# A two-layer hybrid decoder on one core: fp32r products for the bonus and the key norms, and a variance by eight squares on ScalarE

## The chip, the cores and the metric

The kernel runs on one core of a Trainium2 chip. The metric is the device time of one execution in microseconds (us). Before: 1105.77, 1109.89 and 1108.56 us, median 1108.56. Lower is better.

## The reference

Two layers over 256 tokens of width 1024, in float32. Each layer computes a sparse attention, an RWKV-7 recurrence and a gated sum of both, a layer norm, a gated feed-forward of width 2816 and a second layer norm. What bears on the change is the recurrence (16 heads of 64):

```
w = exp(-exp(-softplus(-(w0 + tanh(p_w) @ w2)) - 0.5))     # decay
kk = k * k_k;  kk = kk / max(norm(kk), 1e-12)              # per head
k = k * (1 + (a - 1) * k_a);  b = kk * a
state = state * w_t + (state @ -kk_t) b_t + v_t k_t ;  y_t = state @ r_t
y = (y - mean(y)) * rsqrt(var(y) + GN_EPS) * g_lnx + b_lnx  # per head
y = y + sum(r * k * r_k) * v                                # the bonus
return (y * g) @ w_ob
layer: x = LN(alpha * x + Wout(gA * attention + gB * rwkv));  x = LN(alpha * x + ConvGLU(x))
```

## The kernel before

The weights are streamed from HBM in tiles of 128x1024 fp32 through a ring. Each tile is split: ScalarE (ACT) casts it to fp32r (the high part), VectorE (DVE) subtracts that from the tile (the low part), and `product` (L768 to L773) makes high x high, high x low and low x high on TensorE (PE) into one PSUM bank, as three records. Most products are 128x256; those of `token_major`, the projections that end in a layer norm, are 128x512. An fp32 matmul of PE is two records.

A layer has four rounds (`GROUPS`), each with two blocks of 128 rows, that is 8 units of 64 (4 chunks of time, `NCH`, for each of two blocks). A unit is one (block, chunk) of two heads. A round r is written out by `wkv(r, fill)` on PE (L938): gram matrices, V and tokB turned, then five levels (`LEVELS`) which invert the triangular matrices, then four chunks c through which the state S goes: `Z{c}` (state times arc), `Q{c}`, `S{c}` (the new state, which DVE scales in L1938 and L1940), `y{c}`. Each `fill(n)` is a gap, into which `LEVEL_GAPS` and `CHUNK_GAPS` put a piece of the weight products that are due (the feed of the next round, gates, output projections); `LOGITS` is gap 3 (the attention's logits, L901, which wait for the copy tokB), `SQUARES` is gap 12. The order on every engine is written out by hand; DVE and ACT do their splits between by `mids_up_to` and `splits_up_to`. Engines wait for each other by counting semaphores (`dve_prep(r, "ss")` is the count at which that step of round r is done); no planner moves anything.

The next round's keys are made during the chunks (`prep_...(r + 1)`). The norm of kk: PE sums the squares (`ss`), POOL raises them to the power -1/2 (`head_norm`, L669), PE transposes the 128x8 result (`prep_rnT`, L861), DVE copies it (L1803), and PE spreads it over 128 rows by eight fp32 matmuls (`prep_rnx`, L869); in a layer's first round the same goes on before the round. The decay: DVE makes the cumulated sum `cum` (L1788) and, by a subtraction, the one before each token, `cp` (L1790); ACT exponentiates both (L1420, L1421).

The round's output y is summed by DVE at its end (`y_sum`) and centred by `y_center` (reduction L1951, scaling of the mean L1953, addition L1955); ACT squares it in level 1 of the next round (`y_square`, L1433), DVE sums the squares (`y_var`, L1960), POOL raises to the power -1/2 (L707), DVE scales (`y_scale`, L1964), PE turns it back, ACT applies gain and bias, POOL adds the bonus and multiplies by the gate (`y_out`, L677 and L679). The bonus itself is the matmul L885 in level 3; DVE multiplies it with V. For the last round of a layer the same steps stand behind one another at the layer's end, between the splits of the output projections, with the low half made by `yb_low` (L2407).

At a layer norm `token_major` makes four quarters of the tokens by columns; the last quarter's add (L2040) and statistics (L2043) are followed by the moments, the centring and a diagonal matrix that PE multiplies with (L809).

## Time and profile before

| | us |
|---|---|
| runs | 1105.77, 1109.89, 1108.56 |
| median | 1108.56 |
| the profiled execution's own time | 1107.22 |
| its span (first to last instruction) | 1105.4 |
| granted TensorE clock, mean over the span | 0.995 |

The profile is of one execution. The page gives busy time of each engine; the views are lists of waits (who was waited for, and how long), a timeline of one engine in a window, and windows with the busy time of every engine. A timeline row is: start, duration, engine and line, operation, output and inputs by name, shapes, how many records, and in brackets the idle time before it with the instruction that ended it. Records of one engine overlap in part, so the distance from start to start is what one costs.

### The profile page before, as it was taken

The numbers are of one execution on the slowest core, as the hardware profiler recorded it, in microseconds if no ns is written. First come the engines' busy times: TensorE is split into PE (matmuls) and PEld (weight loads), VectorE is DVE, ScalarE is ACT, GpSimd is POOL, SyncE is SP. The second block draws the span as 40 slices with busy tenths as digits, with TensorE's granted clock in tenths as the row PEclk, the third lists the DMA queues.
The fourth block names the chain that finished last, engine by engine and source line by source line (L and its number), as shares of the span: only waits on it lengthen the run. The fifth ranks groups of instructions, "written<-read, shape, count | busy, mean of one in ns | idle before, by whom it ended". The sixth has DMA issues, their size and how long they took to land. (4 is left out here: it accounts for less than half of the span.)

```text
span 1105.4 us, 31915 instructions
## 1 busy us (share of the span) xinstructions
PE 1077.7 (97%) x13568; PEld 977.2 (88%) x13568; DVE 802.7 (73%) x1471; ACT 569.6 (52%) x1008; POOL 72.2 (7%) x61
## 2 busy tenths in 40 slices
PE   8999999999999999999999999999999999999996
PEld 8878888888997999998898888888888979999885
DVE  3678787868676877774557887878876778777645
ACT  3653555555544555553246445555565445555531
POOL 0000010101001000000100000202011010000001
PEclk9999999999999999999999999999999999999998
DMA  8533232322564666566474323222326637566661
GB/s 302 166 102 118 72 101 80 95 90 89 191 229 135 211 190 189 186 200 197 134 236 142 121 88 98 89 86 81 98 64 229 210 128 226 189 185 189 210 188 56
DMA packets 45526, 165.58 MB, mean 150 GB/s; under 512 B 5168, under 2 KB 5424, under 8 KB 45136
## 3 DMA queue, kind: packets, MB, share of 16 engines
q1 hardware_dynamic: 42736, 154.03, 43.4%
q0 software_dynamic: 1504, 7.47, 2.2%
q8 instruction: 108, 1.77, 0.7%
q10 hardware_dynamic: 1152, 2.10, 0.6%
q14 instruction: 26, 0.21, 0.1%
HBM read 160.44 MB, written 3.15 MB: 148 GB/s over the span
## 5 line engine op out<-in xcount | busy, mean ns | idle before, releaser
L771 PE MATMUL ps<-x_tok_r,mid_hi 128*128 128x256 f32 x576 | 177.1, 307 | 0.5 <-DVE ring_r L1758 0.5
L773 PE MATMUL ps<-x_tok_r,ring_r 128*128 128x256 f32 x576 | 162.2, 282 | 0.0
L772 PE MATMUL ps<-yb_hi,mid_hi 128*128 128x256 f32 x576 | 162.1, 281 | 0.0
L1758 DVE TENSOR_TENSOR ring_r<-ring,mid_hi 128x1024 fp32r<-128x1024 f32 x80 | 97.2, 1216 | 31.1 <-ACT mid_hi L1342 31.0
L771 PEld LDWEIGHTS ps<-x_tok_r,mid_hi 128*128 128x128 f32 x576 | 108.5, 188 | 9.5 <-issue 1.4
L772 PEld LDWEIGHTS ps<-yb_hi,mid_hi 128*128 128x128 f32 x576 | 108.9, 189 | 0.7 <-issue 0.7
L773 PEld LDWEIGHTS ps<-x_tok_r,ring_r 128*128 128x128 f32 x576 | 108.9, 189 | 0.0
L1342 ACT CAST mid_hi<-ring 128x1024 fp32r<-128x1024 f32 x80 | 83.8, 1048 | 34.3 <-PE ps L773 26.6
L2021 DVE TENSOR_TENSOR rs_ks_r<-ring,tha_kkn_r 128x1024 fp32r<-128x1024 f32 x44 | 53.9, 1224 | 19.9 <-ACT tha_kkn_r L1394 19.7
L2021 DVE TENSOR_TENSOR vs_dC_r<-ring,b_k_r 128x1024 fp32r<-128x1024 f32 x44 | 53.7, 1220 | 17.6 <-ACT b_k_r L1394 17.6
L2021 DVE TENSOR_TENSOR X_Y_r<-ring,arc_r 128x1024 fp32r<-128x1024 f32 x42 | 51.3, 1222 | 19.8 <-ACT arc_r L1394 19.8
L2021 DVE TENSOR_TENSOR w_lo<-ring,w_hi 128x1024 fp32r<-128x1024 f32 x42 | 51.4, 1224 | 18.0 <-ACT w_hi L1394 17.9
L1394 ACT CAST tha_kkn_r<-ring 128x1024 fp32r<-128x1024 f32 x44 | 45.9, 1044 | 32.9 <-PE ps L773 32.9
L1394 ACT CAST arc_r<-ring 128x1024 fp32r<-128x1024 f32 x42 | 43.8, 1043 | 28.8 <-PE ps L773 19.6
L1394 ACT CAST b_k_r<-ring 128x1024 fp32r<-128x1024 f32 x44 | 45.9, 1043 | 20.1 <-PE ps L773 20.1
L772 PE MATMUL ps<-oT_r,tha_kkn_r 128*128 128x256 f32 x192 | 54.0, 281 | 0.0
L772 PE MATMUL ps<-oT_r,b_k_r 128*128 128x256 f32 x192 | 53.6, 279 | 0.0
L772 PE MATMUL ps<-oT_r,arc_r 128*128 128x256 f32 x192 | 53.6, 279 | 0.0
L772 PE MATMUL ps<-oT_r,w_hi 128*128 128x256 f32 x192 | 53.5, 279 | 0.0
L1394 ACT CAST w_hi<-ring 128x1024 fp32r<-128x1024 f32 x42 | 43.8, 1044 | 15.5 <-PE ps L773 15.2
L771 PE MATMUL ps<-xT_r,tha_kkn_r 128*128 128x256 f32 x176 | 49.9, 283 | 0.6 <-DVE oT_r L2103 0.6
L773 PE MATMUL ps<-xT_r,rs_ks_r 128*128 128x256 f32 x176 | 49.4, 281 | 0.0
(487 smaller groups left out, 3326.0 us busy)
## 6 DMA issues: line engine op xcount, KB each, us to landing
ring<-stream_dram SPq DMA_DIRECT2D x281, 512.0 KB, 3.7
lora_w<-lora_dram POOLq DMA_DIRECT2D x2, 1536.0 KB, 7.2
W_bt<-rpar_dram POOLq DMA_DIRECT2D x4, 512.0 KB, 5.1
kt_V<-rpar_dram POOLq DMA_DIRECT2D x4, 512.0 KB, 7.1
x_tok<-x_dram SPq DMA_DIRECT2D x2, 512.0 KB, 4.7
v_saved_dram<-vs_dC ACTq DMA_DIRECT2D x4, 256.0 KB, 4.5
x_tok<-x_dram SPq DMA_DIRECT2D x1, 1024.0 KB, 6.2
vf<-v_saved_dram ACTq DMA_DIRECT2D x4, 256.0 KB, 3.8
```

Source lines behind the costliest of these rows:

```text
L771: pe.matmul(dst, lh, rh, start=start, stop=False)
L772: pe.matmul(dst, lh, rl, start=False, stop=False)
L773: return pe.matmul(dst, ll, rh, start=False, stop=stop)
L1342: act.copy(mid_hi[m % NM][:, :], ring[:, n % RING, :]).then_inc(*act_mid.inc(l, m))
L1394: act.copy(w_hi[m % NS], ring[:, n % RING, :]).then_inc(*act_split.inc(l, m))
L1758: dve.tensor_tensor(rounded["ring"][:, k, :], ring[:, k, :], f32(mid_hi[m % NM][:, :]), ALU.subtract).then_inc(*dve_mid.inc(l, m))
L2021: dve.tensor_tensor(w_lo[m % NS], ring[:, n % RING, :], f32(w_hi[m % NS]), ALU.subtract).then_inc(*dve_split.inc(l, m))
```

## The change

1. The bonus matmul is made of two fp32r ones: `bonus_high` on ACT rounds the product r*k*r_k to fp32r, `bonus_low` on POOL subtracts that from it, and PE multiplies both with `bones_r`. `const`, `scratch` and `tmp` get fp32r views; POOL makes `bones_r` and `spread` once at the start.
2. The reciprocal norm is split by POOL in a high and a low part (`head_norm`), two transposes (`prep_rnT`, in the first chunk ahead of its fill) and one DVE copy bring both into 8 rows x 256, and two fp32r products spread them.
3. The decay up to a token and the one before it are two views of one tile, `d_ext`, that has 65 columns to a unit and ones in the first: one exponential in place of two, and `cp` isn't made.
4. The mean is made as before (`y_mean`), but y isn't centred then: at the next round's start ACT squares each of the 8 units with the negative mean as bias and the sum as second output (`y_square`), ahead of the copies of V and tokB; POOL scales, adds the epsilon and raises (`y_rstd`); DVE centres in level 1 (`y_sub_mean`). `y_var` is gone. At a layer's end the same steps stand in the old places, and `yb_low(1)` stands before one more split.
5. In the layer norms the last quarter is made in two eighths (`last_eighth`), in banks 5 and 7, and DVE adds them one by one (`added_last`).
6. The top-k's selection takes one DVE instruction instead of two; of a layer's first round `prep_pend` stands after `topk(1)`, and `prep_v` ahead of the splits.

The diff, cut to its core:

```diff
+        d_ext, dB, tmp = sb("d_ext", [P, NU * (CH + 1)]), sb("dB", [P, GB, T]), sb_or_parts("tmp", [P, GB, T])
+        dA = d_ext[:, 0:GB * T].rearrange("p (b t) -> p b t", b=GB)
+        d_unit = d_ext[:, :].rearrange("p (u s) -> p u s", s=CH + 1)
+        d_before, d_at, d_end = d_unit[:, :, 0:CH], d_unit[:, :, 1:CH + 1], d_unit[:, :, CH]
         gT = sb("gT", [P, GB, T])
         arcs = [sb_or_parts(f"arc{i}", [P, NU, 2, CH]) for i in range(2)]
...
-        rnT = ang[:, :, :, :].rearrange("p a t n -> p (a t n)")[0:8, 0:P]
+        ssm, rn, rn_parts = sb("ssm", [P, 8]), sb("rn", [P, 8]), sb_or_parts("rn_parts", [P, 16])
+        rnT = rounded["scratch"][0:8, 768:768 + T]
+        rn_hi, rn_lo = [rounded["rn_parts"][:, :].rearrange("p (t k j) -> p t k j", t=TT, k=2)[:, :, k, :] for k in range(2)]
+        rkk_hi, rkk_lo = rounded["scratch"][:, 1024:1536], rounded["tmp"][:, :, :].rearrange("p a b -> p (a b)")
+        bones_r = rounded["const"][:, CONST_AT["bones"]:CONST_AT["bones"] + P]
+        spread = rounded["const"][0:8, CONST_AT["rowsel"]:CONST_AT["rowsel"] + GB * P]
+        ln_tail = sb("ln_tail", [P, 24])
...
     pool.wait_ge(*dve_prep(r, "ss"))
     pool.tensor_tensor(rn[:, :], ssm[:, :], half[:, 0:8], ALU.pow).then_inc(*pool_prep.inc(r, "rn"))
+    whole = rn[:, :].rearrange("p (t j) -> p t j", t=TT)
+    pool.wait_ge(*pool_prep(r, "rn"))
+    pool.tensor_copy(rn_hi, whole).then_inc(*pool_prep.inc(r, "rn_hi"))
+    pool.wait_ge(*pool_prep(r, "rn_hi"))
+    pool.tensor_tensor(rn_lo, whole, f32(rn_hi), ALU.subtract).then_inc(*pool_prep.inc(r, "rn_lo"))
+def bonus_low(r):
+    pool.wait_ge(*act_rkk(r, "hi"))
+    if r % GROUPS:
+        pool.wait_ge(*dve_wkv(r, "X0"))
+    pool.tensor_tensor(rkk_lo, flat(tmp), f32(rkk_hi), ALU.subtract).then_inc(*pool_rkk.inc(r, "lo"))
+def y_rstd(r):
+    pool.wait_ge(*act_y(r, "sq"))
+    pool.tensor_scalar(g8[:, 3, :], g8[:, 2, :], 1.0 / N_R, GN_EPS, ALU.mult, ALU.add).then_inc(*pool_y.inc(r, "var"))
+    pool.wait_ge(*pool_y(r, "var"))
+    pool.tensor_tensor(g8[:, 4, :], g8[:, 3, :], half[:, 0:NU], ALU.pow
+                       ).then_inc(*pool_y.inc(r, "rstd"))
 def y_out(r):
...
+pool.wait_ge(inputs_in, 16 * 4)
+pool.tensor_copy(bones_r, C["bones"]).then_inc(exact, 1)
+pool.tensor_tensor(spread, C["rowsel"][0:8, 0:GB * P], C["rowsel"][0:8, GB * P:2 * GB * P], ALU.add).then_inc(exact, 1)
 for l in L2:
     if l:
         small_rows(l)
+        pool.wait_ge(*dve_dense(l - 1, ("up", FB - 1)))
+    pool.memset(d_unit[:, :, 0:1], 1.0).then_inc(chunk_ones, 1)
...
+        bonus_low(r)
+        if g:
+            y_rstd(r - 1)
+            y_out(r - 1)
         if g + 1 < GROUPS:
             head_norm(r + 1)
-        pool.wait_ge(*dve_y(r, "v8"))
-        pool.tensor_tensor(g8[:, 4, :], g8[:, 2, :], half[:, 0:NU], ALU.pow
-                           ).then_inc(*pool_y.inc(r, "rstd"))
-        if not last_round(r):
-            y_out(r)
+    y_rstd(GROUPS * l + GROUPS - 1)
     norm_rows(l, "A")
     norm_rsqrt(l, "A")
...
     pe.wait_ge(*act_prep(r, "kk2"))
     for b in range(GB):
         for t in range(TT):
-            j = 2 * (TT * b + t)
+            j = 2 * (GB * t + b)
             mm = pe.matmul(bank(4)[:, j:j + 2], tmp[:, b, t * P:t * P + P], C["hsel"], start=True, stop=True)
     mm.then_inc(*pe_prep.inc(r, "ss"))
 def prep_rnT(r):
-    pe.wait_ge(*pool_prep(r, "rn"))
-    pe.transpose(bank(4)[0:8, 128:256], rn[:, :], ident).then_inc(*pe_prep.inc(r, "rnT"))
+    pe.wait_ge(*pool_prep(r, "rn_lo"))
+    for t in range(TT):
+        mm = pe.transpose(bank(4)[0:8, P + t * P:2 * P + t * P], rn_parts[:, 8 * t:8 * t + 8], ident)
+    mm.then_inc(*pe_prep.inc(r, "rnT"))
 def prep_rnx(r):
     pe.wait_ge(*dve_prep(r, "rnT"))
+    pe.wait_ge(exact, 2)
     for b in range(GB):
-        for t in range(TT):
-            j = TT * b + t
-            mm = pe.matmul(tok(4)[:, b, t * P:t * P + P], C["rowsel"][0:8, j * P:j * P + P], rnT[:, :],
-                           start=True, stop=True)
+        mm = pe.matmul(tok(4)[:, b, :], spread[:, b * P:b * P + P], rnT, start=True, stop=True)
     mm.then_inc(*pe_prep.inc(r, "rnx"))
...
 def bonus(r):
     l, g = divmod(r, GROUPS)
-    pe.wait_ge(*dve_prep(r, "rkk"))
+    pe.wait_ge(*pool_rkk(r, "lo"))
     pe.wait_ge(*(act_y(r - 1, "yn") if g else dve_att(l, f"lh{g}")))
-    pe.matmul(bank(6), C["bones"], flat(tmp), start=True, stop=True).then_inc(*pe_bonus.inc(r, "bonus"))
+    pe.matmul(bank(6), bones_r, rkk_hi, start=True, stop=False)
+    pe.matmul(bank(6), bones_r, rkk_lo, start=False, stop=True).then_inc(*pe_bonus.inc(r, "bonus"))
 def out_gate(r):
...
             swapped(rkv64(c)[:, b, :], rk[:, u, :], Vc[:, u, :])
             mm = per_head(step64(3)[:, b, :], Y, Zs[:, b, :] if c else akV[:, u, :], u)
         mm.then_inc(*pe_wkv.inc(r, f"Q{c}"))
+        if g + 1 < GROUPS and c == 0:
+            prep_rnT(r + 1)
         fill(15 + 3 * c)
         if g + 1 < GROUPS and c == 0:
             prep_v(r + 1)
-            prep_rnT(r + 1)
         pe.wait_ge(*act_wkv(r, f"Q{c}"))
         for b, u in enumerate(bc(c)):
...
     def token_major(kind, n, lhs, wait, w_norm):
+        def last_eighth(i, j):
+            a = 512 + j * T
+            w = slot_parts(l, kind, i)
+            return product(bank(5 + 2 * j)[:, 0:T], [x[:, P:2 * P] for x in lhs(i)],
+                           [x[:, a:a + T] for x in w], i == 0, i == n - 1)
         def quarter(i, t, j):
             w = slot_parts(l, kind, i)
...
         for i in tail:
-            quarter(i, 1, 1).then_inc(slot_used, 1)
+            mm = last_eighth(i, 0)
+        mm.then_inc(*pe_x.inc(l, f"{w_norm}3"))
+        for i in tail:
+            last_eighth(i, 1).then_inc(slot_used, 1)
     token_major("out", KB, lambda i: (mix_hi[i], mix_lo[i]),
...
 def prep_exp(r):
     g = r % GROUPS
-    act.wait_ge(*dve_prep(r, "cp"))
-    act.activation(flat(dA), flat(dB), ACT.Exp, scale=-DECAY).then_inc(*act_prep.inc(r, "P"))
-    act.activation(flat(dC), flat(dC), ACT.Exp, scale=-DECAY).then_inc(*act_prep.inc(r, "Pp"))
+    act.wait_ge(*dve_prep(r, "cum"))
+    act.activation(d_at, by_unit(dB[:, :, :]), ACT.Exp, scale=-DECAY).then_inc(*act_prep.inc(r, "P"))
     act.activation(flat(dB), flat(dB), ACT.Exp, scale=DECAY).then_inc(*act_prep.inc(r, "iP"))
     act.wait_ge(*pe_prep(r, "ss"))
...
     last.then_inc(*act_prep.inc(r, "kt"))
 def y_square(r):
-    act.wait_ge(zeroed, 3)
-    act.wait_ge(*dve_y(r, "yc"))
-    act.activation(sq[:, :, :], yt[:, :, :], ACT.Square, scale=N_R ** -0.5, bias=half[:, 8:9]).then_inc(*act_y.inc(r, "sq"))
+    act.wait_ge(*dve_y(r, "m2"))
+    for u in range(NU):
+        last = act.activation(sq[:, u, :], yt[:, u, :], ACT.Square, bias=g8[:, 1, u:u + 1],
+                              accum_out=g8[:, 2, u:u + 1])
+    last.then_inc(*act_y.inc(r, "sq"))
 def y_norm(r):
...
     if lev == 1:
         act.wait_ge(*pe_wkv(r, "tokK"))
         act.copy(kt, unit64(5)).then_inc(*act_wkv.inc(r, "tokK"))
-        if r % GROUPS:
-            y_square(r - 1)
+        if r % GROUPS == 0:
+            bonus_high(r)
         mids_up_to(r // GROUPS, mids_by(GAPS * (r % GROUPS) + 4))
         act.wait_ge(*pe_wkv(r, "akV"))
-        if r % GROUPS:
-            act.wait_ge(*dve_y(r - 1, "v8"))
         act.copy(akV[:, :, :], unit64(4)).then_inc(*act_wkv.inc(r, "akV"))
     if lev == 2:
...
         elif nxt:
             act.dma_start(flat(vf), v_dram[g + 1]).then_inc(v_back, 16)
         mids_up_to(l, mids_by(GAPS * g - 1))
+        if g:
+            bonus_high(r)
+            y_square(r - 1)
         act.wait_ge(*pe_wkv(r, "V"))
         act.copy(Vc, unit64(6)).then_inc(*act_wkv.inc(r, "Vc"))
...
     if r:
         dve.wait_ge(*dve_bv(r - 1, "bv"))
     dve.wait_ge(*act_prep(r, "thw"))
-    dve.tensor_scalar(flat(dA), flat(dA), 0.5, 0.5, ALU.mult, ALU.add).then_inc(*dve_prep.inc(r, "s"))
+    dve.tensor_scalar(flat(dC), flat(dC), 0.5, 0.5, ALU.mult, ALU.add).then_inc(*dve_prep.inc(r, "s"))
     dve.wait_ge(*dve_prep(r, "s"))
-    dve.tensor_tensor_scan(flat(dB), C["scan"], flat(dA), 0.0, ALU.mult, ALU.add).then_inc(*dve_prep.inc(r, "cum"))
-    dve.wait_ge(*dve_prep(r, "cum"))
-    dve.tensor_tensor(flat(dC), flat(dB), flat(dA), ALU.subtract).then_inc(*dve_prep.inc(r, "cp"))
+    dve.tensor_tensor_scan(flat(dB), C["scan"], flat(dC), 0.0, ALU.mult, ALU.add).then_inc(*dve_prep.inc(r, "cum"))
 def prep_ss(r):
     dve.wait_ge(*pe_prep(r, "ss"))
...
 def prep_pend(r):
     dve.wait_ge(*act_prep(r, "P"))
-    dve.tensor_copy(pend[:, r % 2, :, :], dA[:, :, CH - 1::CH]).then_inc(*dve_prep.inc(r, "pend"))
+    dve.tensor_copy(pend[:, r % 2, :, :].rearrange("p b c -> p (b c)"), d_end).then_inc(*dve_prep.inc(r, "pend"))
 def prep_rn(r):
     dve.wait_ge(*pe_prep(r, "rnT"))
-    dve.tensor_copy(rnT[:, :], bank(4)[0:8, 128:256]).then_inc(*dve_prep.inc(r, "rnT"))
+    dve.tensor_copy(rnT, bank(4)[0:8, P:P + T]).then_inc(*dve_prep.inc(r, "rnT"))
 def prep_v(r):
...
 def prep_arc(r):
     arc = arcs[r % 2]
-    dve.wait_ge(*act_prep(r, "Pp"))
-    dve.tensor_tensor(arc[:, :, 0, :], by_unit(kkn[:, :, :]), by_unit(dC[:, :, :]), ALU.mult)
-    dve.tensor_tensor(arc[:, :, 1, :], by_unit(rs[:, :, :]), by_unit(dA[:, :, :]), ALU.mult
+    dve.wait_ge(*act_prep(r, "P"))
+    dve.wait_ge(chunk_ones, r // GROUPS + 1)
+    dve.tensor_tensor(arc[:, :, 0, :], by_unit(kkn[:, :, :]), d_before, ALU.mult)
+    dve.tensor_tensor(arc[:, :, 1, :], by_unit(rs[:, :, :]), d_at, ALU.mult
                       ).then_inc(*dve_prep.inc(r, "arc"))
...
     dve.wait_ge(*pe_wkv(r, f"y{NCH - 1}"))
     dve.tensor_tensor(yt[:, :, :], unit64(5), yt[:, :, :], ALU.add).then_inc(*dve_y.inc(r, "y"))
-def y_center(r):
+def y_mean(r):
     dve.wait_ge(*dve_y(r, "y"))
     dve.tensor_reduce(g8[:, 0, :], yt[:, :, :], AX, ALU.add).then_inc(*dve_y.inc(r, "m"))
     dve.wait_ge(*dve_y(r, "m"))
     dve.tensor_scalar(g8[:, 1, :], g8[:, 0, :], -1.0 / N_R, None, ALU.mult).then_inc(*dve_y.inc(r, "m2"))
+def y_sub_mean(r):
     dve.wait_ge(*dve_y(r, "m2"))
+    dve.wait_ge(*act_y(r, "sq"))
     dve.tensor_tensor(yt[:, :, :], yt[:, :, :], g8[:, 1, :].unsqueeze(2).broadcast_to([P, NU, CH]), ALU.add
                       ).then_inc(*dve_y.inc(r, "yc"))
-def y_var(r):
-    dve.wait_ge(*act_y(r, "sq"))
-    dve.tensor_reduce(g8[:, 2, :], sq[:, :, :], AX, ALU.add).then_inc(*dve_y.inc(r, "v8"))
 def y_scale(r):
     dve.wait_ge(*pool_y(r, "rstd"))
+    dve.wait_ge(*dve_y(r, "yc"))
     dve.tensor_tensor(yt[:, :, :], yt[:, :, :], g8[:, 4, :].unsqueeze(2).broadcast_to([P, NU, CH]), ALU.mult
                       ).then_inc(*dve_y.inc(r, "yr"))
...
+            for j in range(2):
+                last = dve.bn_stats(ln_tail[:, 6 * j:6 * j + 6], quarter(k)[:, j * T:j * T + T])
+            last.then_inc(*dve_x.inc(l, f"{w}st{k}"))
+    def added_last():
+        for j, h in enumerate("ab"):
+            dve.wait_ge(*(used(l, kind, n - 1) if j else pe_x(l, f"{w}3")))
+            eighth = quarter(3)[:, j * T:j * T + T]
+            dve.scalar_tensor_tensor(out=eighth, in0=bank(5 + 2 * j)[:, 0:T], scalar=s, in1=eighth, op0=ALU.mult,
+                                     op1=ALU.add).then_inc(*dve_x.inc(l, f"{w}add3{h}"))
+            dve.wait_ge(*dve_x(l, f"{w}add3{h}"))
+            dve.bn_stats(ln_tail[:, 12 + 6 * j:18 + 6 * j], eighth
+                         ).then_inc(*dve_x.inc(l, f"{w}st3" + ("" if j else "a")))
     def moments(t):
         dve.wait_ge(*dve_x(l, f"{w}st{2 * t + 1}"))
-        dve.bn_aggr(ln[:, t, 12:14], ln[:, t, 0:12]).then_inc(*dve_x.inc(l, f"{w}mv{t}"))
+        dve.bn_aggr(ln[:, t, 12:14], ln_tail[:, :] if t else ln[:, 0, 0:12]).then_inc(*dve_x.inc(l, f"{w}mv{t}"))
         dve.wait_ge(*dve_x(l, f"{w}mv{t}"))
         dve.tensor_scalar(ln[:, t, 20:21], ln[:, t, 13:14], LN_EPS, None, ALU.add
...
             dve.match_replace(kp, small[:, 16:24], kp, TAKEN).then_inc(*dve_att.inc(l, f"rep{t}{i}"))
         dve.wait_ge(*dve_att(l, f"rep{t}{TOPK // 8 - 1}"))
-        dve.tensor_scalar(kp, kp, TAKEN / 2, -NEG, ALU.is_lt, ALU.mult).then_inc(*dve_att.inc(l, f"sel{t}"))
+        dve.tensor_scalar(kp, kp, TAKEN / 2, NEG, ALU.is_ge, ALU.mult).then_inc(*dve_att.inc(l, f"sel{t}"))
         dve.wait_ge(*dve_att(l, f"sel{t}"))
-        dve.tensor_scalar(kp, kp, NEG, None, ALU.add).then_inc(*dve_att.inc(l, f"selb{t}"))
-        dve.wait_ge(*dve_att(l, f"selb{t}"))
         dve.tensor_tensor(keep[:, t, t * P:t * P + P], keep[:, t, t * P:t * P + P], C["causal"], ALU.add
                           ).then_inc(*dve_att.inc(l, f"keep{t}"))
...
     topk(0)
     prep_decay(r0)
-    prep_pend(r0)
     prep_ss(r0)
     topk(1, lambda: prep_rn(r0))
+    prep_pend(r0)
     prep_keys(r0)
     prep_keys_scaled(r0)
     prep_arc(r0)
     prep_bk(r0)
+    prep_v(r0)
     mids_up_to(l, FIRST_MIDS + 1)
-    prep_v(r0)
     for g in range(GROUPS):
         r = r0 + g
...
         last.then_inc(*dve_parts.inc(l, f"yb{j}"))
     gated_o(OA_EARLY - 1)
-    y_center(r0 + GROUPS - 1)
+    y_mean(r0 + GROUPS - 1)
     splits_up_to(l, NS)
-    y_var(r0 + GROUPS - 1)
+    y_sub_mean(r0 + GROUPS - 1)
     gated_o(OA_EARLY)
     y_scale(r0 + GROUPS - 1)
     splits_up_to(l, 2 + NS)
     yb_low(0)
     y_out(r0 + GROUPS - 1)
+    yb_low(1)
     splits_up_to(l, 3 + NS)
-    yb_low(1)
     splits_up_to(l, 4 + NS)
     gated_o(3)
     for i in range(4):
...
```

## Rows read from the trace of the kernel before

**Rows 1.** The page: busy time, share of the span and instructions of each engine.

```profile
PE 1077.7 (97%) x13568; PEld 977.2 (88%) x13568; DVE 802.7 (73%) x1471; ACT 569.6 (52%) x1008; POOL 72.2 (7%) x61
```

**Rows 2.** Waits, PE: line waited for, us in total, times, longest.

```profile
PE ps L967 <- DVE vs_dC L1820: 0.8, 1, 0.8
```

**Rows 3.** Timeline, PE, layer 0's up and down products: start us, duration us, instruction.

```profile
486.57 0.28 PE L773 MATMUL ps<-xT_r,X_Y_r 128*128 128x256 f32 x1
...
486.69 0.39 PE L771 MATMUL ps<-tha_kkn_r,yb_hi 128*128 128x512 f32 x1
...
498.57 0.40 PE L771 MATMUL ps<-tha_kkn_r,yb_hi 128*128 128x512 f32 x1
```

**Rows 4.** Timeline, PE, level 3 of round 1: the bonus.

```profile
215.58 1.02 PE L885 MATMUL ps<-tmp,const 128*128 128x512 f32 x2
...
216.53 0.45 PE L944 MATMUL ps<-W_bt,X_Y 32*32 32x32 f32 x32
```

**Rows 5.** Timeline, PE: logits, chunks and a layer's end, idle before in brackets.

```profile
202.38 1.02 PE L901 MATMUL ps<-kT,oT 128*128 128x256 f32 x4
...
229.41 0.27 PE L930 MATMUL ps<-Qs,W_bt 64*64 64x64 f32 x2
...
230.09 1.15 PE L869 MATMUL ps<-ang,const 8*128 8x128 f32 x8 [0.22 <-DVE ang L1803]
...
231.18 0.27 PE L930 MATMUL ps<-S,arc 64*64 64x64 f32 x2
...
239.41 0.27 PE L961 MATMUL ps<-kt_V,ak_rk 64*64 64x64 f32 x2
...
312.40 0.38 PE L771 MATMUL ps<-yb_hi,tha_kkn_r 128*128 128x256 f32 x1 [0.61 <-DVE yb_r L2407]
...
750.46 0.81 PE L901 MATMUL ps<-kT,oT 128*128 128x256 f32 x3
```

**Rows 6.** Timeline, DVE: the mean, a split, the state, a layer norm's add.

```profile
198.70 0.17 DVE L1953 TENSOR_SCALAR g<-g 128x8 f32<-128x8 f32 x1
...
207.17 1.21 DVE L1758 TENSOR_TENSOR ring_r<-ring,mid_hi 128x1024 fp32r<-128x1024 f32 x1
...
229.98 0.29 DVE L1938 TENSOR_TENSOR Sa<-ps,ktV 128x128 f32<-128x128 f32 x1
...
230.30 0.29 DVE L1940 TENSOR_TENSOR S<-Sa,pend 128x128 f32<-128x128 f32 x1
...
239.08 0.28 DVE L1923 TENSOR_TENSOR Zs<-ps,sq 128x128 f32<-128x128 f32 x1
...
747.37 0.17 DVE L1953 TENSOR_SCALAR g<-g 128x8 f32<-128x8 f32 x1
...
1096.48 0.68 DVE L2040 SCALAR_TENSOR_TENSOR x_tok<-ps,x_tok 128x512 f32<-128x512 f32 x1
```

**Rows 7.** Timeline, ACT, softmax of round 1: exponentials with an accumulated sum.

```profile
215.28 0.50 ACT L1455 ACTIVATE scratch<-scratch,small 128x256 f32<-128x256 f32 x1
...
215.77 0.39 ACT L1455 ACTIVATE scratch<-scratch,small 128x128 f32<-128x128 f32 x1
...
216.06 0.19 ACT L1455 ACTIVATION_READ_ACCUMULATOR scratch<-scratch,small 128x1 f32 x1
...
216.16 0.39 ACT L1455 ACTIVATE scratch<-scratch,small 128x128 f32<-128x128 f32 x1
```

**Rows 8.** Timeline, ACT: the copy of tokB in round 1, the last square of layer 0.

```profile
201.46 0.59 ACT L1652 COPY W_bt<-ps 128x512 f32<-128x512 f32 x1
...
300.87 0.72 ACT L1433 ACTIVATE sq<-yt,half 128x512 f32<-128x512 f32 x1
```

**Rows 9.** Timeline, POOL: the power in round 1 and at layer 0's end.

```profile
207.33 2.55 POOL L707 TENSOR_TENSOR g<-g,half 128x8 f32<-128x8 f32 x1 [31.98 <-DVE g L1960]
...
302.91 1.65 POOL L707 TENSOR_TENSOR g<-g,half 128x8 f32<-128x8 f32 x1 [33.89 <-DVE g L1960]
```

**Rows 10.** Windows: us, busy (instructions) PE, PEld, DVE, ACT, POOL, PEclk, DMA share, GB/s.

```profile
361.00:364.50 3.50, 3.50 (x17) 3.25 (x17) 3.04 (x8) 2.62 (x8) 0.00 (x0) 0.52 0.46 150
```

More of the change, by code:

```diff
@@ L567, in trunk @@
         last_round = lambda r: r % GROUPS == GROUPS - 1
[L568 to L569 removed]
+        dve_y = Steps(sem("dve_y"), [["y", "m", "m2", "yc", "yr"] + ["yb1", "yb"] * last_round(r) for r in range(R)])
+        pool_y = Steps(sem("pool_y"), [["var", "rstd"] + ["yb1", "yb"] * (not last_round(r)) for r in range(R)])
         block = ctx.enter_context(nc.Block())
@@ L1297, in token_major @@
                     for i in range(n - NS):
-                        for t in range(TT):
-                            for j in range(2):
-                                mm = quarter(i, t, j)
+                        for t, j in ((0, 0), (0, 1), (1, 0)):
+                            quarter(i, t, j)
+                        for j in range(2):
+                            mm = last_eighth(i, j)
                         mm.then_inc(slot_used, 1)
@@ L2086, in layer_norm @@
                 diagonal(0)
-                added(3)
+                added_last()
                 moments(1)
```

55 lines of the change are left out of this document (32 added, 23 removed).

## The prediction

> **What bounds the kernel now.** I read the page's engine table first: TensorE (PE) is busy 97% of a span of 1105.4 us, VectorE (DVE) 73%, ScalarE (ACT) 52%, GpSimd (POOL) 7% [rows 1]. So an operation counts if it stands on PE, or if PE stops for it. The profiled execution took 1107.22 us, 1.8 more than its span; the runs gave 1105.77 to 1109.89, median 1108.56, 1.34 above it. Second, the idle time ahead of PE's instructions: the stops are few, and the one that this change touches most plainly is the 0.8 us ahead of the V transposes of layer 1, whose V comes late from DVE [rows 2]. Third, the timelines of a round's start, its level 3, its first chunk and a layer's end, beside each other on all four engines; nearly every gap of a round is filled with pieces of weight products, so PE only stops where the chain of the recurrence is longer than the filling.
>
> **What is worth what on PE.** 51 fp32r products 512 wide go from 486.69 to 498.57: 0.233 us each; one 256 wide starts 0.12 before its successor [rows 3]. So a 512-wide one split in two costs PE nothing (180 splits in the layer norms: 0, and 0.02 us each at the outside, 3.6).
>
> **1. Bonus in two fp32r products.** The fp32 512-wide pass holds PE from 215.58 to 216.53, 0.95 us [rows 4]; two of 0.233 take 0.47. The gain is 0.48; I take 0.4, since the first product after another shape tends to start later, times 8 rounds = -3.2. The new ACT cast (about the 0.59 of a 512-wide copy [rows 8]) and the POOL subtraction lie before the end of level 3: their input is made at the end of the previous round, and POOL is busy 7% of the span [rows 1]. They cost 0, and the 0.4 are lost where POOL is late after all.
>
> **2. The norms of the keys.** The spread of the reciprocal norms is eight fp32 matmuls, 230.09 to 231.18, 1.09 us, after a stop of 0.22 for DVE's copy [rows 5]. Two fp32r products take 0.23. Against it stand a second transpose (0.1 to 0.14) and, on POOL, a copy and a subtraction before it. The gross gain is 0.94, but what follows is the state: the group that makes it starts at 229.41 [rows 5], DVE's two adds start 0.57 and 0.89 later and end at 230.59 [rows 6], so PE can't start the next chunk's first matmuls before about 230.65 plus the 0.11 by which the added transpose moves that group. Now it starts them at 231.18. That leaves 0.42 in layer 0; in layer 1 the V product stands between and moves nothing of that chain, and by the order of the code I take 0.18 (an estimate; 0 to 0.9 are the ends). In chunk 2 PE starts L961 at 239.41 [rows 5], at once after DVE's 0.28 us Zs at 239.08 [rows 6], 0.2 us later than its own products would allow; DVE loses a 512-wide subtraction ahead of it (part 3; 0.68 by the 512-wide add of the layer norm [rows 6]), so I take it that 0.19 goes too. Six rounds have a successor: 3 x 0.61 + 3 x 0.37 = -2.9. The first round of a layer has no chain behind it: -0.6 each for the matmuls, and in layer 1 the stop of 0.8 for V [rows 2] goes, since V is made before the split that stood ahead of it: -2.0 together.
>
> **3. One exponential and one subtraction less.** DVE and ACT only. They stand ahead of the next round's arc, which PE reads a fill later. Beyond the 0.19 above I count 0; bounds 0 and -0.5 a round.
>
> **4. The variance in eight squares.** This is the term that decides. A square with an accumulated sum is an ACTIVATE and a read of the accumulator. In the softmax of level 3 such pairs start at 215.28 (256 wide), 215.77 (128 wide), 216.16 (128 wide): 0.49 for 256 and 0.39 for 128 [rows 7]. On that line a 64-wide pair costs 0.33, and eight 2.65 us (bounds: the 256-wide price, 3.9; and 0.2 each, 1.6, if the reads hide). They need the mean, which DVE ends at 198.87 in layer 0 and 747.54 in layer 1 [rows 6], and ahead of the copies of V and tokB, which take 0.59 each [rows 8], 1.07 together, since this engine's records overlap by some 0.1; the logits on PE wait for the latter. They start at 202.38 and 750.46 [rows 5], so 3.51 and 2.92 us after the mean. New: 2.65 + 1.07 + 0.12 for two semaphores = 3.84 after it. PE stands 0.33 in layer 0 and 0.92 in layer 1, three rounds each: +3.8. Behind the waiting logits is everything of PE's queue. Behind the squares on ACT are also the split casts, which come some 0.6 later, and with them DVE's subtractions and the products after them; these are made pieces ahead, so I count 0 (up to 0.5 a round if the lead is short). On DVE a 512-wide centring takes the place of a 512-wide reduction in level 1, and the centring at the round's start goes: hidden.
>
> At the layer's end nothing is between: one square of 0.72 at 300.87 [rows 8], then the reduction, POOL's power of 1.65 at 302.91 [rows 9], and DVE's scaling. With eight pairs 1.9 us are added, some 0.6 taken away with the reduction, 0.2 added by POOL's scale: some 1.0 to 1.4 later. PE already stands 0.61 at 312.40 for the low half of that result [rows 5]; the low half is now made one split earlier, which gives half of it back. I take +0.7 for each of two layers = +1.4 (0 to 4 together).
>
> **5. Layer norms in eighths.** The last quarter's add and statistics end the chain. A 512-wide add takes 0.68 [rows 6], two 128-wide state operations 0.29, so on that line a 256-wide one 0.42, and it starts after half the product. DVE is behind in three of four norms, so the earlier start isn't used, and two more fixed costs stand against one shorter tail: -0.04 for each of three, +0.36 in the last, together +0.25 (bounds -2 and +1).
>
> **6. Top-k.** Two short DVE passes less in each layer (under 0.3 each, by the 128-wide 0.29 [rows 6]); nothing of PE's waits for them before the rounds: 0, at best -0.5 a layer.
>
> **Sum.** -3.2 - 2.9 - 2.0 + 3.8 + 1.4 + 0.25 = -2.7 us: 1104.5 in the profile's own time, 1105.9 on the scale of the median (1108.56 - 2.7), 0.24% faster. About 0.5%, 5.5 us, is what a measurement can tell here from no change; my sum is inside it.
>
> **A rule against row.** The trace shows the 128-wide ACTIVATE with 0.29 us from its start to its read, and 0.10 from the read to the next start [rows 7]. The Trainium skill's page "VectorE: DVE Perf Modes", section "The TRN2 errata — SBUF-src ops pay a fixed extra latency per instruction", gives ScalarE from SBUF to SBUF 224 cycles and one per column at 1.2 GHz, so an estimate of 0.24 for 64 columns; the trace agrees at 128 columns (0.29). It prices no read of an accumulator. By it alone eight squares are 1.92 us, a rival below.
>
> **Clock.** The granted clock stood at 0.52, the level of 1.2 GHz, for 3.5 us after the layer norm of layer 0 [rows 10]. 17 products in 3.5 us are one every 0.21 instead of 0.12. Whether such a stretch falls at another gap is open: +-1.5 us.
>
> **Rivals.**
> A. *The reads cost nothing* (faster). If the squares run at 0.24, eight take 1.92 us: the copy is in time in layer 0 (3.11 < 3.51) and 0.19 late in layer 1: +0.6 instead of +3.8, and at a layer's end +0.7 instead of +1.4. With 0.07 more on the bonus per round: -7.2, 1101.4. For it: the record of a read begins before its ACTIVATE ends [rows 7]. Against: the spacing of the starts, which holds at two widths.
> B. *Eight squares at 0.49 each* (slower). A bias from SBUF and the accumulator could set a floor that doesn't shrink below the 128- or 256-wide price. 8 x 0.16 = 1.3 us more in each of eight places, +10.5: -2.7 + 10.5 = +7.8, 1116.4. It decides from a pair price of 0.33 + 2.7/64 = 0.37 on (there before and after are equal), and passes 0.5% from 0.46. Against: the 128-wide pair already has 0.39.
> C. *DVE and POOL in each other's way.* POOL's power takes 2.55 us beside DVE's split at 207.17, 1.65 at the layer's end [rows 9], while that split takes 1.21 [rows 6], no more than such splits take elsewhere: POOL loses, not DVE, and its power can now start earlier by what the squares come earlier. The Trainium skill's page "GPSIMD Engine Reference", section "8. Key points", says that both share the way to SBUF; if instead DVE's first masks were 0.5 later each round, half of which PE sees: +1.4, 1107.3.
> D. *The chain behind the norms is not the limit* (part 2 at its gross 0.94 in all six rounds, LN gaining 2): -7.5, 1101.1.
>
> **Chances.** Forecast 0.52, A 0.15, D 0.10, B 0.14, C 0.09. The range takes in the cheap end of the squares together with the gross norms (-10, 1098.5) and the dear end with a lost bonus gain of part (+5 beyond, 1113.5); its own part of the forecast is 1102 to 1110. Faster by over 0.5% (under 1103.0): A and D, and a tenth of the forecast: 0.30. Slower by over 0.5% (over 1114.1): most of B, and a little of the forecast: 0.14. Within: 0.56.
>
> **What would show it.** Right: the bonus as two records with 0.45 to 0.5 to L944; two 256-wide records in place of eight in each round; no stop ahead of the V transposes in layer 1; ACT with eight pairs 0.32 to 0.35 apart at a round's start, and PE's logits stopped some 0.3 (layer 0) and 0.9 us (layer 1) for ACT's tokB; the scaling at the layer's end a microsecond later against the product before it. Wrong: a pair spacing under 0.27 or over 0.40; logits without a stop; a new stop in levels 1 to 3 for a split cast or for POOL's bonus low part; a stretch of half clock of over 3 us at a place that had none.

## The result

Eighteen runs of each kernel: before 1104.39 to 1112.86 us, median 1107.01; after 1106.89 to 1116.84, median 1112.30. The ratio is 1.0044 with a 95% interval of 1.0032 to 1.0057: the change makes the kernel 4.9 us slower (3.5 to 6.3). I had forecast 2.7 us faster. The profiled execution of the changed kernel took 1110.64 us, its span is 1108.5, so the pair of traces differs by 3.1 us in span.

The page's engine table and the list of waits of TensorE (PE) after; columns of the second as in [rows 2]:

```profile
PE 1077.8 (97%) x13708; PEld 989.6 (89%) x13708; DVE 793.7 (72%) x1463; ACT 585.2 (53%) x1128; POOL 84.3 (8%) x97
```

```profile
PE ps L1007 <- DVE yt L2021: 2.6, 2, 1.3
PE ps L941 <- ACT W_bt L1710: 2.1, 3, 0.7
...
PE ps L984 <- issue: 2.0, 3, 1.1
PE ps L991 <- issue: 1.2, 3, 0.5
PE ps L895 <- ACT tmp L1457: 0.8, 2, 0.5
```

PE is no less busy than before [rows 1], though some 7 us of matmuls were taken out: by the records' busy time the eight bonuses take 5.3 us instead of 8.4, the eight spreads 4.0 instead of 9.2, and the transposes ahead of them 3.1 instead of 2.2. The V wait of [rows 2] is gone, and there are stops for y at the layers' ends, for ACT's tokB, and "issue": time in which PE waited for nothing that the profile shows. The kernel before had these of them:

```profile
PE ps L951 <- issue: 1.1, 3, 0.5
PE ps L961 <- issue: 1.0, 2, 0.6
PE ps L944 <- issue: 0.4, 1, 0.4
```

PE after: the bonus of a round (answering to [rows 4]), the spread norms and the next chunk, the logits and a layer's end ([rows 5]):

```profile
215.05 0.40 PE L924 MATMUL ps<-scratch_r,const_r 128*128 128x512 f32 x1
215.29 0.39 PE L925 MATMUL ps<-tmp_r,const_r 128*128 128x512 f32 x1
215.60 0.45 PE L984 MATMUL ps<-W_bt,X_Y 32*32 32x32 f32 x32
...
230.72 0.50 PE L909 MATMUL ps<-scratch_r,const_r 8*128 8x256 f32 x2
...
231.57 0.27 PE L970 MATMUL ps<-S,arc 64*64 64x64 f32 x2 [0.35 <-DVE S L1997]
...
306.83 0.38 PE L1007 MATMUL ps<-const,yt 64*64 64x64 f32 x5 [1.26 <-DVE yt L2021]
...
751.26 0.48 PE L941 MATMUL ps<-kT,oT 128*128 128x256 f32 x1 [0.70 <-ACT W_bt L1710]
```

ACT at the same round's start ([rows 7] and [rows 8]):

```profile
747.49 0.35 ACT L1483 ACTIVATE sq<-yt,g 128x64 f32<-128x64 f32 x1 [0.18 <-DVE g L2010]
747.75 0.19 ACT L1483 ACTIVATION_READ_ACCUMULATOR sq<-yt,g 128x1 f32 x1
747.84 0.33 ACT L1483 ACTIVATE sq<-yt,g 128x64 f32<-128x64 f32 x1
...
749.83 0.34 ACT L1483 ACTIVATE sq<-yt,g 128x64 f32<-128x64 f32 x1
...
750.16 0.57 ACT L1708 COPY kt_V<-ps 128x512 f32<-128x512 f32 x1
750.63 0.58 ACT L1710 COPY W_bt<-ps 128x512 f32<-128x512 f32 x1
```

Eight squares run from 747.49 to 750.16, 0.33 each, as the line through the two wider pairs said. So the forecast steps stand in the trace, and yet the time went the other way. To see where, I laid the two traces over each other by PE's instructions (the same matmul in both, and the difference of its start times along the program). In us, plus is slower:

| place | forecast | in the traces |
|---|---|---|
| bonus, 8 rounds | -3.2 | -3.2 (-0.39 to -0.41 each) |
| chunks 0 and 2 of six rounds | -2.9 | -2.8 (chunk 0, with 0.14 for the added transpose: -0.39 in layer 0, -0.15 in layer 1; chunk 2: -0.19) |
| first rounds (norms, V) | -2.0 | -2.2 |
| tokB, six rounds | +3.8 | +3.8 (0.38 in layer 0, 0.9 in layer 1) |
| layers' ends | +1.4 | +1.1 |
| layer norms | +0.25 | about -0.3 |
| spacing of the 256-wide products | 0 | up projection +1.45 in each layer, rounds and what stands ahead of them about +1.4, output projections about -0.7 |
| stops at fixed places of PE's queue (explained below) | 0 | about +0.9 (3.0 after, 2.0 before) |
| a stop for ACT ahead of the sums of squares, at 220.68 | 0 | +0.3 |
| two stretches at half clock, at 120 and 222 us | (+-1.5) | +3.0 |

Together these rows come to 4.2 us, 1.1 more than the 3.1 between the spans. What brings them back is small steps, the plainest of them -0.2 in each of four rounds where PE turns y back. Each row is read from one execution of each kernel. The last two rows are what the prediction named as signs of being wrong: a new stop of PE for ACT, and half clock where there was none.

What was left out of the sum, then: the spacing of the products, the stops without a cause, and more of the half clock. The experiments took the first two apart; none sets the clock by itself.

### The profile page after: what moved, and what is told of

It is laid out like the page before. It is cut to its first block and busy times, and to the rows that moved or that the text cites. A ratio compares the mean times of both kernels' runs of the same rounds, so it can differ in the third digit from the quotient of the medians.

```text
span 1108.5 us, 32308 instructions
## 1 busy us (share of the span) xinstructions
PE 1077.8 (97%) x13708; PEld 989.6 (89%) x13708; DVE 793.7 (72%) x1463; ACT 585.2 (53%) x1128; POOL 84.3 (8%) x97
## 5 line engine op out<-in xcount | busy, mean ns | idle before, releaser
L1940 DVE COPY_PREDICATED X_Y<-masks,ps 128x256 f32<-128x256 uint32 (+1 forms) x80 | 32.9, 414 | 27.6 <-PE ps L970 14.8
```

The lines of the kernel that those rows point to most:

```text
L1940: dve.copy_predicated(out, mask, src).then_inc(*dve_wkv.inc(r, name))
```

## The experiments

Ratios are to the kernel before, run beside each on the same chip, with 95% intervals in brackets; the difference of two variants is taken as the difference of their ratios times 1107 us. Variants on the kernel's own parts that I call "old layout" have this edit of the changed kernel (cut to its core):

```diff
-        d_ext, dB, tmp = sb("d_ext", [P, NU * (CH + 1)]), sb("dB", ...), sb_or_parts("tmp", ...)
+        dB, tmp = sb("dB", ...), sb_or_parts("tmp", ...)
...
         g8 = sb("g8", [P, 5, NU])
+        d_ext = sb("d_ext", [P, NU * (CH + 1)])
```

**a_layout: the change with the old layout.** d_ext is 32 bytes longer than the tile dA whose place it took, so all later tiles moved by 32 bytes. In the old layout nothing stands in dA's place, so the later tiles lie 2048 bytes lower than in the kernel before: their addresses are the old ones modulo 2048, not the old ones.

> The changed kernel with d_ext allocated behind all other tiles, so that every tile has the address of the kernel before modulo 128 bytes again (before, the 2080 bytes of d_ext had moved all later tiles by 32 bytes). Theory P (placing): TensorE's products are slower where the tile that is multiplied and the tile whose next weights are loaded lie alike modulo 64 bytes; in the up projection the spacing returns from 118.0 to 116.7 ns and in the rounds from about 120 to 118.5; the kernel gains 4 to 5 us on the change, ratio to before 0.999 to 1.001. Theory C (clock): the half-speed stretches at 120 and 222 us (1.3 us each) and chance stops made the difference, and the placing of tiles does nothing: ratio 1.003 to 1.005, spacing 118.0. Theory T (terms): my sum's terms were off: the same 1.003 to 1.005.

Measured 1108.39 us, ratio 1.0010 (0.9988 to 1.0032), against 1.0044 for the change: 3.8 us, with some 2.8 us either way by the two intervals.

**b_pad32: the kernel before, with the 32 bytes alone.**

```diff
-        dA, dB, tmp = sb("dA", ...), sb("dB", ...), sb("tmp", ...)
+        dA, pad, dB, tmp = sb("dA", ...), sb("pad", [P, 8]), sb("dB", ...), sb("tmp", ...)
```

> The kernel before with 32 unused bytes behind tile dA, so that all later tiles lie as in the changed kernel; no instruction differs. Theory P: products of the up projection 118.0 ns apart instead of 116.7, those of the rounds near 120 instead of 118.5, in all 4 to 5 us slower, ratio 1.0035 to 1.0045. Theories C and T: ratio 1.000.

Measured 1110.03 us, ratio 1.0027 (1.0013 to 1.0042): 3.0 us (1.4 to 4.6) for 32 unused bytes, clear of no change, if below the 1.0035 to 1.0045 expected. The windows of the up projection in layer 0 (375 to 480 us) of the kernel before, after, a_layout and b_pad32, in this order, with columns as in [rows 10]; PE's count of records, in the first brackets, is what to read:

```profile
375.00:480.00 105.00, 105.00 (x902) 105.00 (x901) 82.15 (x132) 63.79 (x96) 0.00 (x0) 1.00 0.63 197
```

```profile
375.00:480.00 105.00, 105.00 (x892) 105.00 (x891) 80.77 (x131) 62.74 (x95) 0.00 (x0) 1.00 0.63 199
```

```profile
375.00:480.00 105.00, 105.00 (x903) 105.00 (x902) 81.85 (x131) 62.64 (x95) 0.00 (x0) 1.00 0.60 195
```

```profile
375.00:480.00 105.00, 105.00 (x892) 105.00 (x891) 81.43 (x131) 62.64 (x95) 0.00 (x0) 1.00 0.59 194
```

The clock is full and PE has no gap in any of the four, but in the same 105 us it starts 1.1% fewer products with the later tiles 32 bytes on. Over all such products the mean spacing is 116.7 ns (up) and about 118.3 (rounds) in the kernel before and a_layout, 118.1 and about 119.1 after and in b_pad32. The 32 bytes also gain something: with the traces of b_pad32 and the kernel before laid over each other, the output projections end 0.5 us sooner and the down projections 0.4 sooner in each layer, so that of 1.45 us for each up projection and 1.4 in and ahead of the rounds together 2.4 are left.

**b_pad64: 64 bytes in place of 32** (`[P, 16]` in the edit above).

> The kernel before with 64 unused bytes at the same place; no instruction differs. Theory P with a period of 64 bytes: 116.7 ns in the up projection as before, ratio 1.000. If the period is 128 bytes, the later slots lie at 32 in place of 96 and the up projection's spacing could move; if any shift of the tiles costs, as in b_pad32: ratio 1.004. Theory C: 1.000.

Measured 1109.87 us, ratio 1.0017 (1.0001 to 1.0034); up 117.9 ns, rounds about 118.6. So theory P with a period of 64 bytes is wrong: the up projection is slower with 64 too. The total is 1.9 us over the kernel before (0.1 to 3.8), just clear of no change.

**a_best: weights and activations placed apart,** by 32-byte pads ahead of and behind the ring, ahead of mid_hi, behind ln, and around o_hi and yb_hi; otherwise a_layout.

> The changed kernel with all tiles that hold weights (ring, mid_hi and the slots) at 32 or 96 bytes modulo 128 and all that hold activations (x_tok, xT, oT, yb, gates, o_hi, yb_hi) at 0 or 64, by six pads of 32 bytes. Theory P: every 256-wide product is 116.7 ns apart, also in the rounds (1440 products that now take about 120 in the changed kernel and 118.7 before): 3 to 4 us faster than the changed kernel with its old layout, 7 to 9 us faster than the changed kernel, ratio to before 0.995 to 0.997. Theories C and T: ratio 1.003 to 1.005.

Measured 1110.36 us, ratio 1.0030 (1.0010 to 1.0050); up 118.4 ns, rounds 118.5. My rule of placing is refuted: the up projection became slower than in a_layout. What stays shown is that the placing alone moves the kernel by about 3 us (b_pad32); by which rule was not found.

**a_late: the squares behind the copies.** On the old layout:

```diff
-                        y_square(r - 1)
                     act.wait_ge(*pe_wkv(r, "V"))
                     act.copy(Vc, unit64(6)) ...
                     act.copy(bt, unit64(7)) ...
+                    if g:
+                        y_square(r - 1)
```

> The changed kernel with its old layout (d_ext behind all other tiles), and with the eight squares of a round behind ACT's copies of V and tokB instead of ahead of them. If the stops of TensorE ahead of the logits (0.3 us in three rounds of layer 0, 0.9 in three of layer 1) are the squares' price, they go and nothing replaces them, since POOL's power has some 3 us of room: 3.6 us faster than the changed kernel with the old layout, ratio to before about 0.998. The rival: the split cast behind the squares comes 2.6 us later than before the change and TensorE waits for its product's low half, so that the gain is 0 to 1 us, ratio 1.000 to 1.001.

Measured 1112.85 us, ratio 1.0051 (1.0033 to 1.0069), slower than with the squares in front. PE's waits, and the place in the timeline:

```profile
PE ps L971 <- ACT W_bt L1529: 6.5, 6, 1.1
```

```profile
701.20 0.27 PE L971 MATMUL ps<-W_bt,X_Y 64*64 64x64 f32 x2 [1.09 <-ACT W_bt L1529]
```

The logits no longer wait, but the copy of the first level's W on ACT, which stands behind the squares and a split cast, is now late, 1.1 us in each of six rounds: both stories of the expectation missed this one. The rounds' stops for the squares grow from about 3.5 us to 6.5, and ACT has no hole of 2.65 us in that stretch.

**a_shift96 and b_shift128: more instructions in PE's queue.** Ahead of PE's first instruction:

```diff
+                if l == 0:
+                    for _ in range(192):   # 256 in b_shift128; two of them make one instruction
+                        pe.wait_ge(zeroed, 1)
                 turned_half(l, "T", 0)
```

> The changed kernel with its old layout and 96 more instructions in TensorE's queue ahead of its first one (waits for a semaphore that is long up, while it waits for the constants anyway). Theory F (fetch): TensorE's instructions come in blocks of 256 over queue q8, and TensorE stops in the middle of the small matmuls of levels 3 and 4 where a block ends there (record 8898, 18370, 20674, all 194 modulo 256, 0.9 to 2.0 us each, in each of three traces of the changed kernels): with 96 more, the stops leave these records and appear 96 records earlier in the code or nowhere; by the spacing of the blocks in the trace 1 to 2.5 us less in all, ratio to before 0.998 to 1.000. Rival: the stops belong to the matmuls at which they stand (a late operand): they stay at the same code, ratio 1.001.

> The kernel before with 128 more instructions in TensorE's queue at the same place. Theory F: the ends of the blocks move into denser code; stops of 0.5 to 2 us appear in the levels of the rounds, in all 1 to 4 us slower, ratio 1.001 to 1.004. Rival (a late operand, or chance): nothing moves but up to 0.5 us at the start, ratio 1.000.

Measured 1113.90, ratio 1.0060 (1.0039 to 1.0081), and 1120.24, ratio 1.0121 (1.0097 to 1.0146), both outside what was expected. The waits weren't free: PE's first matmul came 6.6 and 9.9 us later. Less these, a_shift96 is 1.1 us faster than a_layout and b_shift128 3.5 us slower than the kernel before, as theory F has it, though the first isn't clear of noise (some 3 us either way). Behind the start, the stops moved as theory F says. PE in a_layout, where they stood:

```profile
707.29 0.22 PE L985 MATMUL ps<-W_bt,X_Y 32*32 32x32 f32 x2
```

```profile
709.29 0.29 PE L985 MATMUL ps<-W_bt,X_Y 32*32 32x32 f32 x13 [1.78 <-issue]
```

```profile
763.35 0.26 PE L985 MATMUL ps<-W_bt,X_Y 32*32 32x32 f32 x6 [1.08 <-issue]
```

In a_shift96 these two matmuls follow without a stop; laid over a_layout the program gained 2.0 and 1.3 us there and 1.0 at a third place, 264.19, and another stop appeared (1.1 us lost at 824.02). Through PE's queue (weight loads, matmuls and waits counted from its first record) the fourteen traces have 56 stops of 0.2 us and more at record 193 or 194 modulo 256 that the view gives to "issue", 50 of them at small matmuls, with and without the shift. Behind the start the only other ones given to "issue" are two in every trace, 0.4 to 0.5 us, always ahead of the same two matmul groups (L951 before, L991 after), whatever their record is modulo 256: those belong to the code and not to the queue's blocks. The blocks are seen in the page of the changed kernel:

```profile
q8 instruction: 109, 1.79, 0.6%
```

109 packets of 16,384 bytes for PE's 27,908 records: 256 records each. In a_layout one such packet starts at 706.86, 3.0 us after PE passed record 18113 (193 modulo 256) at 703.82, and PE goes on at 709.29, 2.4 after the packet's start. So it is at every one of the 56 stops: PE goes on 2.2 to 2.8 us after the last packet of q8 started. At the block ends without a stop that time is anything from 0 to 20 us. This ties the stops to the packets and leaves no room for a late operand. The Trainium skill's page "Runtime: NRT & Kernel Launch", section "Instruction fetch mechanics", says that instructions are refilled in blocks of 16 KiB, 256 of them, and that crossing one is mostly hidden; the trace agrees on the block, and here it isn't always hidden where PE takes 256 records in under about 4 us. Of the 261 blocks that went that fast (less the stop itself) in the fourteen traces 51 ended in one, of the 1246 slower ones 5.

**a_oldvar: the old variance.** On the old layout: `y_center` at the round's start, one 512-wide square in level 1, `y_var`, and POOL's power behind it, all as in the kernel before; the rest of the change stays.

> The changed kernel with its old layout and with the variance made as before (one square of 512 in level 1, DVE's reduction, y centred at the round's start); all other parts of the change stay. By the measured stops of the squares (3.7 us in the rounds, about 1.2 at the layers' ends) it is 4.5 to 5 us faster than the changed kernel with the old layout: ratio to before 0.996 to 0.997. If DVE's old centring and reduction had cost TensorE something too, less: ratio 0.998 to 1.000.

Measured 1103.53 us, ratio 0.9973 (0.9949 to 0.9998). Against a_layout that is 0.37%, 4.1 us, with an interval of some 0.4 to 7.7.

**o_tiny96: a_oldvar with a shift of 96 records that costs nothing at the start.**

```diff
+                if l == 0:
+                    pe.wait_ge(zeroed, 3)
+                    for _ in range(24):        # 32 in b_tiny128; four records each
+                        pe.matmul(bank(7)[0:32, 0:32], kiT[0:32, 0, 0:32], kiT[0:32, 0, 0:32], start=True, stop=True)
                 turned_half(l, "T", 0)
```

> The changed kernel with its old layout, the variance made as before, and 24 fp32 matmuls of 32x32 on zeros ahead of TensorE's first instruction (96 records, under 2 us of the 4.6 that it waits there for the constants), their result read by nobody. Theory F (fetch in blocks of 256): the stops of TensorE inside groups of small matmuls, 3.5 us in the trace of the same kernel without them, fall to about 2.2 (what the spacing of the blocks gives for 96), all at records 193 or 194 modulo 256; ratio to before 0.995 to 0.997, against 0.9973. Rival: the shift does nothing without the start-up cost of the waits: 0.9973 again with the stops at the same places of the code.

Measured 1098.37 us (1096.41 to 1100.10), ratio 0.9915 (0.9902 to 0.9928): the best version, 9.4 us faster than the kernel before. This is more than either story expected: 0.58%, 6.4 us, under a_oldvar, where theory F had 1.3. The traces show the theory's part, since the stops at the blocks' ends fell from 3.2 to 1.4 us and the spans differ by 1.4 us; the mean granted clock over the runs rose from 0.9936 to 0.9967, which is 3.4 us by the reckoning under a_tiny96 below. That the shift brought the steadier clock isn't shown, and the two ran on different chips. The small matmuls end before the constants land; PE's start, and its stops without a cause at L983 (2.8 us in a_oldvar):

```profile
1.39 2.76 PE L1176 MATMUL ps<-kiT 32*32 32x32 f32 x48 [1.39 <-POOL kiT L716]
```

```profile
PE ps L983 <- issue: 0.7, 1, 0.7
```

**b_tiny128: the kernel before with a shift of 128 records.** No other edit.

> The kernel before with 32 such matmuls (128 records) at the start. Theory F: stops in the levels of the rounds of 4 to 5 us in place of 1.3, as in the trace with 128 waits, now without the 9.9 us at the start: ratio 1.0025 to 1.004. Rival: 1.000.

Measured 1112.42 us, ratio 1.0049 (1.0031 to 1.0067), a little more than expected and as much as the whole change, from 32 small matmuls that put off PE's first product by 0.2 us and move the blocks' ends. The stops there are 5.8 us in the trace, against 1.4 in the kernel before, and behind the longest, at 151.40, a stretch at half clock begins that the kernel before doesn't have. PE's waits, and one place:

```profile
PE ps L944 <- issue: 3.4, 5, 1.2
PE ps L967 <- issue: 1.8, 1, 1.8
```

```profile
767.89 0.30 PE L944 MATMUL ps<-W_bt,X_Y 32*32 32x32 f32 x13 [1.21 <-issue]
```

The kernel before had 0.4 of this at L944, 1.0 at L961 and none at L967.

**o_newplace: a_oldvar with d_ext where the change puts it.**

> The changed kernel with the variance made as before and d_ext where the change puts it, so that all later tiles lie 32 bytes further than in the kernel of the second call's last run. Placing: products of the rounds 119.5 ns apart instead of 118.4, of the up projection 118.1 instead of 116.7: 3 to 4 us slower than with the old layout, ratio to before 1.000 to 1.001. Rival (the spacing is chance of the execution, as the 117.8 and 120.0 of single layers in two traces of the old layout suggest): 0.9973.

Measured 1107.73 us, ratio 0.9999 (0.9980 to 1.0017), 2.9 us over a_oldvar: the third pair that prices the 32 bytes (3.8, 3.0 and 2.9). By itself this pair isn't clear of noise (some 3.4 us either way); its spacing is, with 118.1 ns in both up projections against 116.7.

**a_tiny96: the whole change, old layout, shift of 96.**

> The whole change with its eight squares, with the old layout and the 24 small matmuls at the start: beside the third call's first run it differs in the variance alone. By the two traces with and without the squares (a_layout against a_oldvar, ratios 1.0010 and 0.9973) the squares cost 4.1 us: ratio to before 0.995. If they cost only what stands as TensorE's stops ahead of the logits (3.7 us less the 0.65 that DVE's reduction cost at the layers' ends): 0.9945. Rival: much of what the old variance won was fewer stops for instructions and a steadier clock, which the shift gives by itself: 0.992 to 0.993.

Measured 1107.77 us, ratio 0.9990 (0.9972 to 1.0008). Against o_tiny96, which differs in the variance alone, that is 0.75%, 8.3 us (5.9 to 10.7): twice the expected. PE's stops for the squares are 6.4 us in the two traces laid over each other (0.9 and 2.6 in the rounds of the two layers, 1.5 at each layer's end), of which 0.1 to 0.2 a round and 0.4 at the end of layer 0 is given back. In a_oldvar and a_layout, laid over each other, the same stops are 6.4 us too. So the 4.1 and the 8.3 us price the same stops, and their intervals overlap; that the squares cost more in the one than in the other isn't shown. Part of the 8.3 is clock. The first window is of a_tiny96, the second the same stretch of o_tiny96; PEclk is the last but two:

```profile
769.00:775.00 6.00, 6.00 (x46) 5.26 (x45) 1.16 (x4) 2.15 (x5) 2.05 (x3) 0.50 0.00 0
```

```profile
762.00:768.00 6.00, 6.00 (x94) 5.51 (x95) 2.31 (x6) 3.25 (x8) 2.05 (x3) 1.00 0.13 49
```

Half the clock, half the records. The mean granted clock over the runs is 0.9927 in a_tiny96 and 0.9967 in o_tiny96; 0.004 of 1105 us is 4.4 us, since at half clock the products lose half of the stretch. Stops and clock together reach the 8.3, and more.

## Why the prediction was wrong

**Right, by its own steps.** Bonus, key norms with their chain as the limit (PE stood 0.35 us for S at 231.57), chunk 2, the first rounds, the pair's price, the stops ahead of the logits, and the layers' ends: all within 0.3 us of the sum's terms. From the end of the mean (747.46) to the logits (751.26) it is 3.80 us, where I had 3.84. The rule weighed in the prediction gave an estimate of 0.24 for a 64-wide activation; the trace shows 0.26 from start to read, and 0.09 more for the read that it doesn't price. So rival A fell by the reads, B by the slope.

**The steps that failed.** First, part 3: "DVE and ACT only" for the one exponential less, and "Beyond the 0.19 above I count 0". The new tile behind it is 32 bytes longer and moves all tiles that lie behind it, and this costs 2.9 to 3.8 us in three comparisons, and b_pad32 has no other edit. I costed what instructions do and not where tiles come to lie. Second, the sum of PE's edits held instructions only by their durations. Their number also shifts the ends of the blocks of 256 in PE's queue. In the pair of traces this was +0.9 us (2.3 us of stops instead of 1.4; by the start times around them 3.0 instead of 2.0), in a_layout 4.4 us of stops; b_tiny128 shows that such a shift can make the kernel 4.9 us slower. Third, the clock was kept as "+-1.5": its mean over the runs is 0.9951 before and 0.9939 after, 1.3 us. 3.2 (the mean of the three), 0.9 and 1.3 are 5.4 of the 7.6 between -2.7 and +4.9. The other 2.2 stay open: the intervals of the comparisons, 1.4 us either way for the result alone, are as wide.

The spread of stops from trace to trace (2.3 after, 4.4 in a_layout, with the same queue) says that one pair of traces prices this step only roughly.

The two added stretches of the changed kernel:

```profile
119.00:123.00 4.00, 4.00 (x47) 3.67 (x34) 1.80 (x4) 1.11 (x3) 0.14 (x1) 0.57 0.01 4
222.00:225.50 3.50, 3.50 (x53) 3.17 (x44) 1.44 (x2) 0.60 (x3) 0.00 (x0) 0.56 0.02 5
```

The kernel before had a granted clock of 1.00 in both windows. The second stretch begins a microsecond after PE stood 0.5 us for ACT at 220.68, where the kernel before doesn't stand; the first 1.6 us after a stop of 0.24 at 117.71. But the kernel before has this stop of 0.24 too, at 118.10, and keeps its clock. In a_tiny96 the stretches come after the stop of the layer's end and after a stop for instructions at 765.9. That stops bring them is thus likely, and no more: a_shift96 has less of the stops for instructions than b_tiny128 (1.5 and 5.8 us) and the lower clock (0.9918 and 0.9950), so how many follow from how much stays open.

**Rivals.** C fell: POOL's power no longer takes 2.55. In all six rounds it takes 1.64 (1.96 at the layers' ends, where it was 1.65), and that beside a split of DVE of the same form as in [rows 9] and [rows 6]:

```profile
751.30 1.64 POOL L701 TENSOR_TENSOR g<-g,half 128x8 f32<-128x8 f32 x1
```

```profile
751.67 1.21 DVE L1816 TENSOR_TENSOR ring_r<-ring,mid_hi 128x1024 fp32r<-128x1024 f32 x1
```

So such a split beside it does not make it long, and what did in the kernel before is open. The Trainium skill's page "GPSIMD Engine Reference", section "8. Key points", has both engines share the way to SBUF; this pair shows no loss from it on either side. D was half right on the sign of the layer norm: from the start of PE's last record to the end of the span it is 8.9 us instead of 9.4, and PE's stop between the halves of the other norms is 1.97 instead of 2.09. The 256-wide add does take 0.42. But its earlier start isn't what gains: from the start of PE's last record to the end of DVE's last instruction it is 5.78 us instead of 5.54, so in the last norm the eighths cost 0.2, not far from the 0.36 of the sum, and what is behind DVE's last instruction takes 3.1 us instead of 3.9. It is so in all fourteen traces: 3.10 to 3.11 with the changed kernel's layer norms, 3.56 to 3.88 with the old ones. Why the end is shorter stays open. The two adds:

```profile
1100.08 0.42 DVE L2112 SCALAR_TENSOR_TENSOR x_tok<-ps,x_tok 128x256 f32<-128x256 f32 x1
...
1100.88 0.41 DVE L2112 SCALAR_TENSOR_TENSOR x_tok<-ps,x_tok 128x256 f32<-128x256 f32 x1
```

**What my priced parts are worth.** The terms without the squares sum to -7.9 us. With the squares taken back the kernel is as fast as before with the new places of the tiles (o_newplace, ratio 0.9999), -3.0 us with the old ones (a_oldvar), and -9.4 with a shift of the queue besides (o_tiny96). That the last is near -7.9 is in part luck, since the clock was steadier there than before. The squares cost 4.1 or 8.3 us in two comparisons whose intervals overlap, where I had 5.2.

## What to carry to other kernels

When PE is the bound and a change is worth a few microseconds, keep the places of the existing tiles (put new ones behind all others) and compare several shifts of its instruction queue before judging: b_pad32 and b_tiny128 moved this kernel by 3 and 5 us with no other edit. Lay two traces over each other by instruction and read the steps of the difference, for a sum of correct terms can still have the wrong sign. And an engine with idle time (ACT, 53% busy) has no room for 2.65 us in a stretch in which its next copy is awaited; moving the block only changes who waits.
